# Group norm's reciprocal root moved from VectorE to GpSimd, between the pooling groups

## What was changed

VectorE stops at the mean and variance of each head (`bn_aggr`) and signals GpSimd. GpSimd adds epsilon, raises to the power -0.5, negates the mean and multiplies, four operations on 128x4 values. These are put between the pooling groups: the roots of chunks 0 and 1 ahead of the pooling, 2 and 3 within the first half, 4 and 5 within the second, 6 and 7 behind it. Before it aggregates a chunk, VectorE waits until the factors of the chunk before are done; before it computes a chunk's factors, GpSimd waits until ScalarE has used those of the chunk before. Two of the weight loads (12 and 15) move in GpSimd's order as well. `pooling` now does one group for each call; its operations are the same.

```diff
@@ -213,7 +212,7 @@
         s_xn1, s_xn2 = sem("s_xn1"), sem("s_xn2")
         s_rot = sem("s_rot")
         s_sbf = sem("s_sbf")
-        s_gn, s_nmr, s_idn = sem("s_gn"), sem("s_nmr"), sem("s_idn")
+        s_gn, s_agg, s_rstd, s_nmr, s_idn = sem("s_gn"), sem("s_agg"), sem("s_rstd"), sem("s_nmr"), sem("s_idn")
         s_pl, s_pbf, s_carry = sem("s_pl"), sem("s_pbf"), sem("s_carry")
         s_mix = sem("s_mix")
         s_a2P, s_a2D = sem("s_a2P"), sem("s_a2D")
@@ -246,7 +245,8 @@
         inv = [stat[:, 48 + i * 8:56 + i * 8] for i in range(3)]
         bst = stat[:, 72:96].rearrange("p (h s) -> p h s", h=H)
         mv = stat[:, 96:104].rearrange("p (h s) -> p h s", h=H)
-        nmr, gv, gy, gt, gh = (stat[:, 104 + 4 * i:108 + 4 * i] for i in range(5))
+        nmr, rstd, gv, nmean = (stat[:, 104 + 4 * i:108 + 4 * i] for i in range(4))
+        mhalf = stat[:, 141:142]
         fx = stat[:, 124:140]
         epsc = stat[:, 140:141]
 
@@ -575,7 +575,7 @@
                 act.wait_ge(s_nmr, NTB * s + i + 1)
                 for h in range(H):
                     o_ = bank("o", s, i, h // 2)[:, (h % 2) * 256:(h % 2 + 1) * 256]
-                    ins = act.activation(out=o_, in_=o_, func=AF.Identity, scale=gy[:, h:h + 1], bias=nmr[:, h:h + 1])
+                    ins = act.activation(out=o_, in_=o_, func=AF.Identity, scale=rstd[:, h:h + 1], bias=nmr[:, h:h + 1])
                 ins.then_inc(s_idn, 1)
 
             def step(s, kind, i):
@@ -748,18 +748,11 @@
                         dve.wait_ge(*full("o", s, i, h // 2))
                     ins = dve.bn_stats(out=bst[:, h, :], in_=bank("o", s, i, h // 2)[:, (h % 2) * 256:(h % 2 + 1) * 256])
                 chain(ins)
+                if NTB * s + i > 0:
+                    dve.wait_ge(s_nmr, NTB * s + i)
                 for h in range(H):
                     ins = dve.bn_aggr(out=mv[:, h, :], in_=bst[:, h, :])
-                chain(ins)
-                chain(dve.tensor_scalar(out=gv, in0=mv[:, :, 1], scalar1=EPS, scalar2=None, op0=ALU.add))
-                chain(dve.tensor_single_scalar(out=gt.bitcast(I32), in_=gv.bitcast(I32), scalar=1, op=ALU.arith_shift_right))
-                chain(dve.tensor_scalar(out=gy.bitcast(I32), in0=gt.bitcast(I32), scalar1=-1.0, scalar2=MAGIC, op0=ALU.mult, op1=ALU.add))
-                chain(dve.tensor_scalar(out=gh, in0=gv, scalar1=-0.5, scalar2=None, op0=ALU.mult))
-                for _ in range(2):
-                    chain(dve.tensor_tensor(out=gt, in0=gy, in1=gy, op=ALU.mult))
-                    chain(dve.scalar_tensor_tensor(out=gt, in0=gt, scalar=1.0, in1=gh, op0=ALU.mult, op1=ALU.mult))
-                    chain(dve.scalar_tensor_tensor(out=gy, in0=gt, scalar=1.5, in1=gy, op0=ALU.add, op1=ALU.mult))
-                dve.scalar_tensor_tensor(out=nmr, in0=mv[:, :, 0], scalar=-1.0, in1=gy, op0=ALU.mult, op1=ALU.mult).then_inc(s_nmr, 1)
+                ins.then_inc(s_agg, 1)
 
             def swish(s, i):
                 dve.wait_ge(s_idn, NTB * s + i + 1)
@@ -805,6 +798,7 @@
             dve.memset(Sbf[0][:], 0.0).then_inc(s_init, 1)
             dve.memset(uh[:], 0.0).then_inc(s_init, 1)
             dve.memset(epsc, EPS).then_inc(s_init, 1)
+            dve.memset(mhalf, -0.5).then_inc(s_init, 1)
             dve.wait_ge(l_cf, 16)
             for s in range(NT):
                 if s == 0:
@@ -883,28 +877,41 @@
-            def pooling(s, half):
-                for g in range(4):
-                    src = uh[:, g, :]
...
+            def group_rstd(s, i):
+
+                n = NTB * s + i
+                if n > 0:
+                    pool.wait_ge(s_idn, n)
+                pool.wait_ge(s_agg, n + 1)
+                pool.tensor_scalar(out=gv, in0=mv[:, :, 1], scalar1=EPS, scalar2=None, op0=ALU.add).then_inc(s_rstd, 1)
+                pool.wait_ge(s_rstd, 3 * n + 1)
+                pool.tensor_tensor(out=rstd, in0=gv, in1=mhalf.broadcast_to([128, H]), op=ALU.pow).then_inc(s_rstd, 1)
+                pool.tensor_scalar(out=nmean, in0=mv[:, :, 0], scalar1=-1.0, scalar2=None, op0=ALU.mult).then_inc(s_rstd, 1)
+                pool.wait_ge(s_rstd, 3 * n + 3)
+                pool.tensor_tensor(out=nmr, in0=nmean, in1=rstd, op=ALU.mult).then_inc(s_nmr, 1)
+
+            def pooling(s, half, g):
+                src = uh[:, g, :]
+                dst_ = pbf[:, g, half * HT:(half + 1) * HT]
+                pool.wait_ge(*free("pu", s, 0, half, g))
...
+                if g == 3:
+                    pool.tensor_copy(out=uh[:, :, 0:16], in_=uh[:, :, 512:528]).then_inc(s_carry, 1)
 
...
@@ -926,17 +933,34 @@
             pool.dma_start(out=pwb[:].rearrange("p g d -> p (g d)"), in_=pw_d).then_inc(l_pw, 16)
             load(0, 3, 4)
             pool.wait_ge(l_cf, 16)
+            pool.wait_ge(s_init, 5)
             for s in range(NT):
                 load(s, 5, 6)
                 for j in range(2):
                     for tb in range(NTB):
                         rotary(s, j, tb)
                     load(s, 7 + 2 * j, 8 + 2 * j)
+                group_rstd(s, 0)
+                group_rstd(s, 1)
                 load(s, 11)
-                pooling(s, 0)
-                load(s, 13, 12)
-                pooling(s, 1)
-                load(s, 14, 15)
+                pooling(s, 0, 0)
+                group_rstd(s, 2)
+                pooling(s, 0, 1)
+                pooling(s, 0, 2)
+                group_rstd(s, 3)
+                pooling(s, 0, 3)
+                load(s, 13)
+                pooling(s, 1, 0)
+                group_rstd(s, 4)
+                pooling(s, 1, 1)
+                load(s, 12)
+                pooling(s, 1, 2)
+                group_rstd(s, 5)
+                pooling(s, 1, 3)
+                load(s, 14)
+                group_rstd(s, 6)
+                load(s, 15)
+                group_rstd(s, 7)
                 for half in range(2):
                     for cb in range(8):
                         mix(s, half, cb)
```

More of the change, by code:

```diff
@@ L27 @@
 GAM = [1.0 - 2.0 ** (-5.0 - h) for h in range(H)]
-MAGIC = 1597463007.0
 C_G, C_Q, C_V0, C_K, C_V1, C_GA0, C_PU, C_GA1, C_RET0, C_POOL, C_RET1, C_WO = 0, 2, 3, 4, 5, 6, 7, 8, 11, 12, 13, 14
@@ new lines, in pooling @@
+            def pooling(s, half, g):
+                src = uh[:, g, :]
+                dst_ = pbf[:, g, half * HT:(half + 1) * HT]
+                pool.wait_ge(*free("pu", s, 0, half, g))
+                for lv in range(g + 1):
+                    sh = 1 << lv
+                    lo = 2 * sh - 1
+                    dst = ptmp[lv % 2]
+                    chain(pool.tensor_tensor(out=dst[:, lo:528], in0=src[:, lo:528], in1=src[:, lo - sh:528 - sh], op=ALU.add))
+                    src = dst
+                other = ptmp[(g + 1) % 2]
+                iw = invcnt[:, g, 15:16].broadcast_to([128, 512])
+                chain(pool.tensor_tensor(out=other[:, 16:528], in0=src[:, 16:528], in1=iw, op=ALU.mult))
+                ins = pool.tensor_tensor(out=dst_, in0=other[:, 16:528], in1=uh[:, g, 16:528], op=ALU.subtract)
+                if s == 0 and half == 0:
+                    chain(ins)
+                    chain(pool.tensor_tensor(out=fx, in0=src[:, 16:32], in1=invcnt[:, g, :], op=ALU.mult))
+                    ins = pool.tensor_tensor(out=pbf[:, g, 0:16], in0=fx, in1=uh[:, g, 16:32], op=ALU.subtract)
+                ins.then_inc(s_pbf, 1)
+                pool.wait_ge(s_pbf, 8 * s + 4 * half + g + 1)
+                if g == 3:
+                    pool.tensor_copy(out=uh[:, :, 0:16], in_=uh[:, :, 512:528]).then_inc(s_carry, 1)
```

## The computation

```python
ret = retention_chunkwise(qh, kh, vh)          # chunks of 128 tokens, 4 heads, 256 values each
mu = jnp.mean(ret, axis=-1, keepdims=True)
var = jnp.mean(jnp.square(ret - mu), axis=-1, keepdims=True)
ret_n = ((ret - mu) * lax.rsqrt(var + EPS)).reshape(B, S, RET_V_W) * gn_gain
y_ret = (silu(g) * ret_n) @ w_ret_up
...
# multiscale_pool: moving sums over windows of 2, 4, 8 and 16 tokens, one window for each group of 128 channels
outs.append((csg - shifted) / cnt - uf[..., sl])
```

## The kernel as it stood

| | before |
|---|---|
| time, median of 3 runs | 1982.99 us (1981.07 to 1983.38) |
| the profiled execution: its time, span | 1982.36 us, 1980.7 us |
| TensorE (PE) busy | 1901.6 us (96%) |
| VectorE (DVE) busy | 966.2 us (49%) |
| ScalarE (ACT) busy | 716.9 us (36%) |
| GpSimd (POOL) busy | 539.3 us (27%) |
| granted TensorE clock, mean of a core | 0.994 to 0.997 |
| chain of waits, by engine | PE 87%, DVE 6%, issue 2%, DMA 2%, ACT 1% |

### Profiler output for the unedited kernel

How to read it: one execution, slowest core, us unless ns; L and a number is a source line. 1 busy time by engine, 2 the same in 40 slices (tenths; PEclk the granted TensorE clock), 3 DMA queues, 4 the chain that set the end, 5 groups by cost and what they waited for, 6 DMA issues and landing times.

```text
span 1980.7 us, 29298 instructions; the slowest of 8 cores (1976.8 to 1980.7 us)
## 1 busy us (share of the span) xinstructions
PE 1901.6 (96%) x9760; PEld 908.6 (46%) x9760; DVE 966.2 (49%) x1908; ACT 716.9 (36%) x1277; POOL 539.3 (27%) x613
## 2 busy tenths in 40 slices
PE   2999899999999999999999999999999998999998
PEld 1444444444445444444444544444444454444443
DVE  2457653343635756234464675523465466543225
ACT  1455514123345543312244652422224466141112
POOL 0135432112023732311103453122101444421220
PEclk9999999999999999999999999999999999999999
DMA  9445455355646236445383334643456242453432
GB/s 196 91 74 80 93 136 99 53 109 94 137 77 108 53 96 148 76 86 121 59 183 64 75 65 122 134 85 70 104 107 146 44 86 57 117 106 64 86 64 85
DMA packets 41583, 190.64 MB, mean 96 GB/s; under 512 B 12000, under 2 KB 12256, under 8 KB 25056
## 3 DMA queue, kind: packets, MB, share of 16 engines
q0 software_dynamic: 18576, 134.36, 39.3%
q1 hardware_dynamic: 22864, 54.43, 8.1%
HBM read 306.34 MB, written 16.78 MB: 163 GB/s over the span
## 4 chain that ended last, share of the span: by engine, by line
PE 87%; DVE 6%; issue 2%; DMA 2%; ACT 1%; DVEq 0%; SPq 0%; ACTq 0%
PE ps L348 83%; DMA gx<-x 2%; PE ps L354 2%; DVE stat L749 1%; DVE stat L761 1%; DVE stat L759 1%; DVE stat L760 1%; PE ps L423 1%; ACT ps L578 1%; PE ps L410 1%; PE ps L411 1%; DVE St L786 0%; DVE stat L756 0%; DVE stat L757 0%; PE ps L398 0%
## 5 line engine op out<-in xcount | busy, mean ns | idle before, releaser
L348 PE MATMUL ps<-ring,hT 128*128 128x512 bf16 x2048 | 461.0, 382 | 0.0
L348 PE MATMUL ps<-ring,mem 128*128 128x512 bf16 x2048 | 447.4, 379 | 0.0
L348 PE MATMUL ps<-sgh,ring 128*128 128x512 bf16 x2048 | 445.3, 379 | 0.0
L716 DVE TENSOR_TENSOR gx<-ps,gx 128x512 f32<-128x512 f32 x320 | 220.2, 690 | 219.4 <-PE ps L348 219.2
L652 ACT ACTIVATE scr<-ps 128x512 f32<-128x512 f32 x256 | 152.8, 597 | 461.5 <-PE ps L348 461.5
L348 PEld LDWEIGHTS ps<-sgh,ring 128*128 128x128 bf16 x2048 | 199.8, 98 | 238.1
L348 PE MATMUL ps<-hT,ring 128*128 128x512 bf16 x1280 | 308.4, 385 | 0.0
L348 PEld LDWEIGHTS ps<-ring,mem 128*128 128x128 bf16 x2048 | 199.5, 98 | 236.7
L348 PEld LDWEIGHTS ps<-ring,hT 128*128 128x128 bf16 x2048 | 198.4, 98 | 225.3 <-issue 4.4
L923 POOL DMA_DIRECT2D ring<-wall x128 | 71.1, 556 | 824.7 <-PE ps L348 788.3
L852 DVE TENSOR_TENSOR mem<-scr 128x512 bf16<-128x512 f32 x128 | 88.6, 692 | 350.5 <-ACT scr L652 350.5
(11 more groups left out here) (82 smaller groups left out, 1626.4 us busy)
## 6 DMA issues: line engine op xcount, KB each, us to landing
ring<-wall POOLq DMA_DIRECT2D x128, 1024.0 KB, 10.3
gx<-x SPq DMA_DIRECT2D x40, 512.0 KB, 7.3
out<-gx SPq DMA_DIRECT2D x32, 512.0 KB, 3.2
vzx<-x SPq DMA_DIRECT2D x24, 512.0 KB, 5.2
rows<-rows SPq DMA_DIRECT2D x3, 512.0 KB, 8.8
cst<-cosT SPq DMA_DIRECT2D x4, 256.0 KB, 5.1
cst<-sinT SPq DMA_DIRECT2D x4, 256.0 KB, 7.3
cbs<-cb SPq DMA_DIRECT2D x1, 288.0 KB, 4.1
```

Of the source, the lines that this page charges most:

```text
L348: ins = pe.matmul(out, lhsT=lhsT, rhs=rhs, start=i == 0, stop=i == len(pairs) - 1)
L716: dve.tensor_tensor(out=x_, in0=bank(*name)[:], in1=x_, op=ALU.add).then_inc(free(*name)[0], 1)
```

## Timing with the edit

Faster: a run takes 0.88% less time than it did.

The changed kernel takes 1965.96 us (median of 4 runs, 1964.49 to 1966.23) against 1982.97 us before: 17.0 us less, a ratio of 0.9912 with a 95% interval of 0.9898 to 0.9926. The profiled execution has a span of 1964.5 us, against 1980.7.

What follows compares the result with a forecast made beforehand. The prediction took TensorE, busy for 96% of the span, to set the time. Waits removed, 18.5 us, less 9.5 us given back made a gain of about 9 us: 1974 us, range 1963 to 1987 us.

Steps and rivals of the forecast that it cites:

- the eleven operations would leave VectorE's queue and 17 to 20 us of waits would go with them: VectorE's queue ahead of the state update: about 6.7 us removed, saving 17 to 20 of TensorE's 20.9 us of waits.
- four operations on GpSimd take 1.5 to 2 us: GpSimd's queue: four small dependent operations, estimated from a 0.26 us copy at 1.5 to 2 us a chunk.
- the carry copy would be late, ScalarE would stall, and the output products would wait for the state copy: Between pooling halves: carry copy moves from 663.55 to about 668, stalling ScalarE's eviction, state copy and TensorE's output products.
- 8 to 11 us would be given back: Late carry copy in each of four tiles: about 2 us lost, some more in the first, 8 to 11 us together.
- The sum, 18.5 less 9.5: Whole kernel: 18.5 us of removed state-update waits less 9.5 us given back, a gain of about 9 us.
- a power of 2 us or more could turn the sign: GpSimd's power at 2 us or more delays carry copy and roots: 7 us lost per tile, near 1990 us; slower 0.16.

## Afterwards

### Why the prediction was right in its direction and range, and where it was wrong

**The main cause.** TensorE had waited 20.9 us for VectorE's state update, and in the changed kernel these waits are 0; 10.0 us of other waits came in, and the clock gave an estimated 3.4 us, as short stretches in which TensorE's granted clock is 1.2 instead of 2.4 GHz (half-clock stretches) became fewer. The 20.9 us had come from a chain of eleven small operations on VectorE. It takes 2.9 us alone, and GpSimd's pooling stretched it to 5.3 to 7.3 us in four chunks of each tile, because a small VectorE operation that starts within a pooling operation lasts until that one ends (0.84 us instead of 0.17). With the moving sums of the pooling left out and the whole chain kept on VectorE, the old kernel took 1958.96 us, with 4.4 us of these waits. Three parts of the change work on this, and they do not add up: GpSimd's new order, the time without pooling that its root brings, and the chain's leaving VectorE. The new order of GpSimd's weight loads and pooling groups, made alone, gave 1972.52 us: 4.9 us of waits and an estimated 6.8 us of clock. That order with GpSimd's root as unread work, VectorE's chain still in place and in use, gave 1960.5 us. The change as a whole gave 1965.96 us.

**That the eleven operations would leave VectorE's queue and 17 to 20 us of waits would go with them.** The waits went, 20.9 us. The reason was only half of it: with the eleven operations put back in their old place the changed kernel still took 1966.05 us, with 0.7 us more of waits and no half-clock stretch in a retention stage. GpSimd's root brings 2 us without a pooling operation, right where VectorE's chain runs (4.3 us instead of 6.6 in the third chunk of a tile). The relief of VectorE's queue was worth 11.8 us where GpSimd does not set the pace: 1952.22 us without and 1964.0 us with the chain, both with a multiplication in place of the power.

**That four operations on GpSimd take 1.5 to 2 us.** They took 2.0 us (643.90 to 645.90), 1.04 of it the power.

**That the carry copy would be late, ScalarE would stall, and the output products would wait for the state copy.** The first two came as told: the copy at 666.79, a stall of 3.61 us. The third is the step that failed: also in the kernel before, the output products of 669.68 needed the copy started at 654.40 and not the one of 667.15. The output products of a chunk read the state copy of the chunk before, so this copy had most of a chunk of slack, and TensorE's waits for it stayed at 6.3 us.

**That 8 to 11 us would be given back.** 10.0 us of new waits came, but at another place: 6.0 us for the gate evictions, 3.3 us more for ScalarE's evictions into `pbf` (the pooling branch), 0.7 us for the pool channels. In the second tile ScalarE waits 1.87 us in the middle of its queue for a chunk's root that stands behind a pooling group on GpSimd, and evicts the gate product late. With a multiplication in place of the power the waits for the gate evictions and the pool channels are gone, and 0.8 us for `pbf` is left. That the size fitted is chance.

**The sum, 18.5 less 9.5.** Measured by waits it is 20.9 less 10.0, 10.9 us, close to the 9 forecast. The gain was 17.0 us because the sum had no term for two things. One is the clock: half-clock stretches in the retention stages of the slowest core fell from four to two, an estimated 3.4 us. The other is the order of the loads, which the diff showed and the prediction left out; it acts through both the waits and the clock, so its 11.4 us when made alone are not to be added to the rest. About 2 us of the difference are not assigned.

**That a power of 2 us or more could turn the sign.** It was not tried. The slope is steep, though: 0.84 us less for each root made the kernel 13.7 us faster, an estimated 3.4 us of it by the clock.

### What to carry to other kernels

Before small operations are moved off VectorE, compare their length where GpSimd runs long operations beside them with where it does not: if they are stretched, a few microseconds without GpSimd's long operations, placed beside the chain, can bring as much as the move. A small job that stands behind long groups in an in-order queue comes late for whoever waits for it; to do it ahead of them is the obvious remedy, which no run here tried. A load that waits for a far-off event should not stand in front of ready work. When a gain is made of several parts, try each alone: here the place of one weight load, which looked like a side effect, gave two thirds of the gain by itself.

### What the runs showed of the hardware

- A pooling operation on GpSimd holds a small VectorE operation that starts within it until it ends: 0.84 us instead of 0.17 for a 128x4 operation with one SBUF input (L756 of the kernel before), 0.81 instead of 0.16 with two (L759). The state update, which reads PSUM and SBUF, took 0.75 us for two with and without pooling beside it.
- GpSimd's power on 128x4 elements took 1.04 us, a multiplication of the same shape 0.20 us. While the power ran, VectorE's operations took 0.16 to 0.17 us, one of them with two SBUF inputs (L754 of the kernel with the chain put back), although the power reads SBUF as the pooling does. By the Trainium skill, SBUF — State Buffer, section "SBUF: two separate sides", the operation that starts first holds the shared pair for its whole instruction; the rows for the power differ from that, and the measurement decides.
- A stretch of granted clock at 1.2 GHz cost 1.7 us where two cores with the same waits were compared. It came right behind a wait of 2.1 us on one core, and the other core had that wait and no such stretch. With the new order of loads alone the longest of TensorE's waits for the state update is 1.6 us and no core has a half-clock stretch in a retention stage; with the chain put back into the changed kernel the longest is 2.0 us and there is none either. So the longest wait alone does not decide it, and what does stays open.
